# Later places for the small experts' ScalarE and VectorE work, between the weight chunks

## The diff under test

On ScalarE and VectorE the token tile is evacuated after chunk 0 and no longer ahead of it. In a small step on ScalarE `low_rows_y` moves from behind chunk 0 to behind chunk 2, `at_evac` from behind chunk 7 to behind chunk 5, and `y_store` from behind chunk 3 to behind chunk 6; a small expert's `gelu` moves from the end of its step to behind chunk 0 of the next one. In a large step `at_evac` stands behind chunk 6 and `y_store` behind chunk 4. On VectorE `swiglu` becomes `clip` and `gated`, and a small expert's `gated` stands behind chunk 0 of the next step. On TensorE the fold of y and the turning of the activations stand behind chunk 2 (before: behind chunks 1 and 3), in a large step the next tokens are turned behind the first down chunk, and the bias of the next expert waits for `sig_rdy` and `up_rdy` in place of `act_rdy`. No operation is added or dropped.

```diff
@@ -1871,28 +1871,27 @@
 
             def step(n, s, where, before, stored, small, small1, small2, nth=None, picked=None, yn=None):
 
-                xt_evac(n, by_place(n) if picked is None else picked, small)
-                for c in range(EARLY if yn is None else 0, 4):
+                for c in range(EARLY if yn is None else 0, KT):
+                    if c == 1:
+                        xt_evac(n, by_place(n) if picked is None else picked, small)
+                        if small1:
+                            gelu(n - 1, None, nth)
+                        if yn is None:
+                            act.wait_ge(gmt_mm, 1)
+                            s_.activation(gmT[0:3 * E, :], ps[0:3 * E, 6, :], ACT.Copy).then_inc(gmt_rdy, 1)
+                    if c == 3 and small2:
+                        low_rows_y(s, before(CHUNKS - 1), stored)
+                    if c == (6 if small else 7):
+                        at_evac(n - 1, small1)
+                    if c == (7 if small2 else 5) and yn is not None:
+                        y_store(yn, s, before(CHUNKS - 1), stored, folded=nth - 1 if small2 else None)
                     split_hi(act, where(c))
-                    if c == 0 and small2:
-                        low_rows_y(s, before(CHUNKS - 1), stored)
-                    if c == 1 and yn is None:
-                        act.wait_ge(gmt_mm, 1)
-                        s_.activation(gmT[0:3 * E, :], ps[0:3 * E, 6, :], ACT.Copy).then_inc(gmt_rdy, 1)
-                if yn is not None:
-                    y_store(yn, s, before(CHUNKS - 1), stored, folded=nth - 1 if small2 else None)
-                for c in range(4, KT):
+                for c in range(KT, CHUNKS):
+                    if c == CHUNKS - 1 and small:
+                        low_rows(where(KT - 1))
                     split_hi(act, where(c))
-                at_evac(n - 1, small1)
-                for c in range(KT, CHUNKS - 1):
-                    split_hi(act, where(c))
-                if small:
-                    low_rows(where(KT - 1))
-                    split_hi(act, where(CHUNKS - 1))
-                    gelu(n, where(KT - 1), nth)
-                else:
+                if not small:
                     gelu(n, where(KT - 1))
-                    split_hi(act, where(CHUNKS - 1))
 
             at_step = lambda n: lambda c: place(n, c)
 
@@ -1911,7 +1910,7 @@
             with act.Fori(3, SMALLS + 1) as m:
                 for s in range(2):
                     step(2 * m + s, s, lambda c: lap(m, s, c), lambda c: lap(m, s, c - CHUNKS), m - 1,
-                         s == 1, s == 0, s == 1, m, yn=2 * m + s - 2)
+                         s == 1, s == 0, s == 1, m if s else m - 1, yn=2 * m + s - 2)
             for n in range(2 * SMALLS + 2, E):
                 fixed_step(n, n // 2 - 1)
             def first_row(t):
@@ -2174,7 +2173,7 @@
                 link(v.tensor_tensor(gm, gm, maskb, ALU.mult))
                 v.tensor_tensor(gm, gm, gsum[:].unsqueeze(2).to_broadcast([P, TT, E]), ALU.mult).then_inc(gm_rdy, 1)
 
-            def swiglu(n, gu_end, folded=None):
+            def clip(n, gu_end, folded=None):
                 rows = P if folded is None else TWO
                 if folded is None:
                     wait_used(dve, gu_end)
@@ -2182,10 +2181,17 @@
                     dve.wait_ge(fold_mm, 2 * folded - 1)
                 v.tensor_scalar(two(act_b[0:rows, :]), ps[0:rows, 2:4, :], 1.0 - LIMIT, 1.0 + LIMIT, ALU.max, ALU.min
                                 ).then_inc(up_rdy, 1)
+
+            def gated(n, small=False):
+                rows = TWO if small else P
                 dve.wait_ge(sig_rdy, n + 1)
                 dve.wait_ge(up_rdy, n + 1)
                 v.scalar_tensor_tensor(out=act_b[0:rows, :], in0=sig_b[0:rows, :], scalar=sat[0:rows, 0:1],
                                        in1=act_b[0:rows, :], op0=ALU.min, op1=ALU.mult).then_inc(act_rdy, 1)
+
+            def swiglu(n, gu_end):
+                clip(n, gu_end)
+                gated(n)
 
             def turned_lo(n, ev_sem, hi_part, lo_part, lo_sem, small):
                 dve.wait_ge(ev_sem, n + 1)
@@ -2251,16 +2257,27 @@
                     tail_gates(n - 4)
 
             def step(n, where, small, small1, nth=None, done=0, side=0):
-                x_lo(n, small)
                 for c in range(KT):
+                    if c == 1:
+                        x_lo(n, small)
+                        if small1:
+                            gated(n - 1, True)
+                    if c == 7 and not small:
+                        a_lo(n - 1, small1)
                     if c >= done:
                         split_lo(dve, where(c))
                     beside(side, c)
-                a_lo(n - 1, small1)
+                if small:
+                    a_lo(n - 1, small1)
                 for c in range(KT, CHUNKS - 1):
                     split_lo(dve, where(c))
-                swiglu(n, where(KT - 1), nth if small else None)
-                split_lo(dve, where(CHUNKS - 1))
+                if small:
+                    split_lo(dve, where(CHUNKS - 1))
+                    clip(n, None, nth)
+                else:
+                    clip(n, where(KT - 1))
+                    split_lo(dve, where(CHUNKS - 1))
+                    gated(n)
 
             at_step = lambda n: lambda c: place(n, c)
             def tail_rows():
@@ -2534,24 +2551,29 @@
 
             def step(n, s, where, nxt, yn, halves, small, small1, small2, small_next, nth=None, last=False):
 
-                pe.wait_ge(act_rdy, n)
+                pe.wait_ge(sig_rdy, n)
+                pe.wait_ge(up_rdy, n)
                 bias(n, halves, small)
                 pe.wait_ge(xt_lo, n + 1)
-                for c in range(4):
+
+                def turn_next():
+                    if nxt is not None:
+                        xt(n + 1, 1 - s, nxt, small_next)
+                    if last:
+                        tail_turn()
+
+                for c in range(KT):
                     gate_up(where(c), c, small)
-                    if c == 1 and small2:
-                        fold_y(s, nth - 1)
-                at_turn(n - 1, small1)
-                for c in range(4, KT):
-                    gate_up(where(c), c, small)
+                    if c == 2:
+                        if small2:
+                            fold_y(s, nth - 1)
+                        at_turn(n - 1, small1)
                     if c == 4 and yn is None:
                         pe.wait_ge(onehots, 2)
                         tokens(block_p, block_t, ps[:, 7, S // 2:S // 2 + NB])
                 pe.wait_ge(at_lo, n)
-                if nxt is not None:
-                    xt(n + 1, 1 - s, nxt, small_next)
-                if last:
-                    tail_turn()
+                if small:
+                    turn_next()
                 if yn is not None:
                     pe.wait_ge(y_ev, yn)
                 else:
@@ -2559,8 +2581,11 @@
                     pe.wait_ge(tok_rdy, 2)
                 for c in range(4):
                     down(where(KT + c), c, small1)
-                    if c == 0 and small:
-                        fold(nth)
+                    if c == 0:
+                        if small:
+                            fold(nth)
+                        else:
+                            turn_next()
 
             def tail_turn():
                 pe.wait_ge(tail_g, TOPK + 2 * TT)
```

## What the kernel has to compute

```python
def moe_ffn(h, router_w, router_b, w_gu, b_gu, w_down, b_down):
    ...
    def expert_block(args):
        x_blk, e = args
        gu = x_blk @ w_gu[e] + b_gu[e]                      # 128x1024 @ 1024x2048
        gate = jnp.minimum(gu[:, :D_FF], SWIGLU_LIMIT)
        up = jnp.clip(gu[:, D_FF:], -SWIGLU_LIMIT, SWIGLU_LIMIT)
        act = (up + 1.0) * (gate * jax.nn.sigmoid(SWIGLU_ALPHA * gate))
        return act @ w_down[e] + b_down[e]                  # 128x1024 @ 1024x1024

    yb = lax.map(expert_block, (xb, block_e)).reshape(rows, D)
    y = jnp.zeros((N, D), h.dtype).at[stok].add(yb[dest] * sg[:, None].astype(h.dtype))
```

## Where the time went without the edit

| what | value |
|---|---|
| time, median of 3 runs | 1574.99 us (1573.71 to 1575.59) |
| the profiled execution's own time | 1574.38 us |
| its span | 1572.6 us |
| TensorE busy over the span | 1451.9 us, 92% |
| VectorE busy | 1325.1 us, 84% |
| ScalarE busy | 1024.4 us, 65% |
| from 1000 to 1100 us: TensorE, VectorE, ScalarE busy | 93.59, 88.84, 82.66 us |
| from 1000 to 1100 us: granted clock, DMA share, DMA rate | 1.00, 0.98, 378 GB/s |

### Its profile

The page is one execution under the profiler, slowest core; times in us unless marked ns, Lnnn a source line. Parts: engine busy times, 40 slices in busy tenths (PEclk is TensorE's granted clock), DMA queues, the critical chain, the costliest instruction groups (busy, mean ns, idle before and its releaser), DMA issues.

```text
span 1572.6 us, 21827 instructions
## 1 busy us (share of the span) xinstructions
PE 1451.9 (92%) x7973; PEld 1077.2 (68%) x7973; DVE 1325.1 (84%) x1081; ACT 1024.4 (65%) x848; POOL 236.4 (15%) x239
## 2 busy tenths in 40 slices
PE   4999989998889989899999989898999989899996
PEld 3674468666668767676777767676777767676773
DVE  6987666487989989898897989898897989889887
ACT  4332333344557877778786877778687877778672
POOL 4343031001040101111010101101010101100070
PEclk9999999997999999999999999999999999999998
DMA  9788520216679999999999999999999999999992
GB/s 363 268 314 331 123 96 29 73 74 231 260 283 371 422 399 368 377 377 371 373 401 376 391 382 383 380 374 390 369 388 377 384 376 383 373 384 379 373 372 93
DMA packets 88518, 504.50 MB, mean 321 GB/s; under 512 B 11264, under 2 KB 12592, under 8 KB 37136
## 3 DMA queue, kind: packets, MB, share of 16 engines
q1 hardware_dynamic: 74256, 454.11, 74.6%
q0 software_dynamic: 9376, 35.13, 6.8%
q10 hardware_dynamic: 4832, 14.51, 2.4%
HBM read 473.84 MB, written 29.88 MB: 320 GB/s over the span
## 4 chain that ended last, share of the span: by engine, by line
PE 66%; DVE 17%; ACT 6%; issue 5%; DMA 3%; POOL 1%; ACTq 1%; SPq 0%; DVEq 0%; POOLq 0%
PE ps L2478 35%; DVE w_lo L1646 10%; PE ps L2491 9%; ACT w_hi L1640 4%; PE ps L2451 2%; PE ps L1462 2%; PE ps L1390 2%; PE ps L1376 2%; PE ps L1382 2%; PE ps L1379 1%; DMA Wt<-in_ada_w 1%; PE ps L1384 1%; DVE aTl L2196 1%; PE ps L2513 1%; PE ps L2574 1%
## 5 line engine op out<-in xcount | busy, mean ns | idle before, releaser
L1646 DVE TENSOR_TENSOR w_lo<-w_raw,w_hi 128x2048 fp32r<-128x2048 f32 x384 | 862.2, 2284 | 119.5 <-ACT w_hi L1640 119.3
L1640 ACT ACTIVATE w_hi<-w_raw 128x2048 fp32r<-128x2048 f32 x384 | 722.6, 1912 | 153.0 <-PE ps L2478 139.4
L2491 PE MATMUL ps<-w_hi,xTh 128*128 128x512 f32 x448 | 195.5, 436 | 50.5 <-DVE w_lo L1646 47.4
L2478 PE MATMUL ps<-w_hi,xTh 128*128 128x512 f32 x576 | 230.0, 399 | 9.3 <-DVE w_lo L1646 7.1
L2478 PE MATMUL ps<-w_lo,xTh 128*128 128x512 f32 x576 | 226.0, 392 | 0.0
L1693 POOL TENSOR_TENSOR carried<-iotaE 128x1 f32<-128x1 f32 x64 | 57.3, 895 | 991.7 <-PE ps L2451 839.8
L2491 PE MATMUL ps<-w_lo,xTh 128*128 128x512 f32 x448 | 185.7, 414 | 0.0
L2491 PEld LDWEIGHTS ps<-w_hi,xTh 128*128 128x128 f32 x448 | 89.2, 199 | 104.0 <-DVE w_lo L1646 79.9
L2478 PE MATMUL ps<-w_hi,xTl 128*128 128x512 f32 x576 | 155.9, 393 | 0.0
L2478 PEld LDWEIGHTS ps<-w_hi,xTh 128*128 128x128 f32 x576 | 108.7, 189 | 40.0 <-DVE w_lo L1646 7.5
L2478 PEld LDWEIGHTS ps<-w_hi,xTl 128*128 128x128 f32 x576 | 109.3, 190 | 23.4
(11 more groups left out here) (479 smaller groups left out, 1955.5 us busy)
## 6 DMA issues: line engine op xcount, KB each, us to landing
w_raw<-in_moe_w_gu SPq DMA_DIRECT2D x256, 1024.0 KB, 6.9
w_raw<-in_moe_w_down SPq DMA_DIRECT2D x128, 1024.0 KB, 7.0
Wt<-in_ada_w SPq DMA_DIRECT2D x10, 1024.0 KB, 4.9
y_rows<-Wt POOLq DMA_DIRECT2D x1, 9728.0 KB, 28.6
Wt<-in_ada_w SPq DMA_DIRECT2D x16, 512.0 KB, 11.6
Wt<-in_w_in SPq DMA_DIRECT2D x4, 2048.0 KB, 10.6
y_rows<-R ACTq DMA_DIRECT2D x16, 512.0 KB, 7.2
R<-in_ada_w SPq DMA_DIRECT2D x6, 1024.0 KB, 8.5
```

What stands on the lines that cost most here:

```text
L1640: nc.scalar.activation(w_hi[:, at[-1] % HI_SLOTS, :], w_raw[:, at[-1] % RAW_SLOTS, :], ACT.Copy).then_inc(hi_rdy, 1)
L1646: nc.vector.tensor_tensor(w_lo[:, s, :], w_raw[:, s, :], w_hi[:, at[-1] % HI_SLOTS, :].bitcast(F32), ALU.subtract).then_inc(lo_rdy, 1)
L2478: ins = mm(ps[:, bank0 + c, :], x[:, k, :], w[:, 512 * (banks * i + c):512 * (banks * i + c) + 512], start=(first and i == 0 and x is xh a ...
L2491: ins = mm(ps[:, bank0 + c, :], xt2[:, k, :], w[:, 512 * (banks * i + c):512 * (banks * i + c) + 512], start=(first and i == 0 and part == 0),
```

## On the chip

The kernel now needs 4.1% less time.

| | before | after |
|---|---|---|
| time, median of 4 runs each | 1575.29 us | 1512.73 us (1508.51 to 1514.86) |
| ratio after to before | | 0.9594, 95% interval 0.9561 to 0.9627 |
| span of the profiled execution | 1572.6 us | 1513.0 us |
| from the first small y store to the last, 13 pairs | 914.63 us | 859.62 us |
| mean of a pair | 70.36 us | 66.12 us |

The kernel is 62.6 us faster. Of the 59.6 us between the two profiled spans, 55.0 lie in the 13 pairs of a large and a small expert between the stores of the first and the last small expert (914.63 less 859.62), 5.2 behind them (80.8 less 75.6 us), and ahead of them the new kernel takes 0.6 us more. The store itself stands three chunks later in its step in the new kernel, which lengthens the stretch ahead and shortens the one behind, so of the last two numbers only the sum of 4.6 us can be read.

The account below looks back on a forecast made before the run. TensorE was taken as the busiest engine, held up in small steps by ScalarE's queue order. 3 us over 14 pairs is 42 us, less about a quarter leaves 32: 1575 - 32 = 1543 us, range 1528 to 1566 us.

Parts of the forecast that it names:

- two copies blocking ScalarE's queue: Small step: low rows of y wait 3.1 us, two y stores 4.7 us, with high parts behind them that could be ready.
- The 3 us a pair for TensorE's waits: Small step: 3 of the 3.9 us that TensorE waits for low parts of chunks were expected to go.
- VectorE's slower pace on small chunks: Small step: the rest of TensorE's 3.9 us wait stays, since a small chunk costs VectorE more than TensorE.
- Each of these copies behind one to three more chunks, when its input should be ready: ScalarE's queue, small step: the later places let VectorE start the step with its lead intact; no work added or removed.
- counter-case: DMA at share 0.98 already the limit, later turned tiles add 0.3 us per pair: 1579 us; chance of slower 0.06.
- The quarter taken off for late loads: Weight loads: a pair 3 us shorter needs 395 GB/s, near the top, so about a quarter of 42 us comes back.
- 42 less 10, or 32 us: Whole kernel: 3 us a pair over 14 pairs is 42 us; less about a quarter for late loads leaves 32 us.

## Afterwards

### Why the prediction was wrong

The forecast was 1543 us with a range of 1528 to 1566; the kernel took 1512.7 us. The direction and the place were right, the size was half of what came. Two steps carry most of the miss: 10 us taken off for loads that would arrive late, where no load was waited for, and TensorE's clock, put at nothing, which gave 11 us. A pair below is a large and a small expert, one after the other, and the small step is the small one's; an undisturbed pair is one without a fall of the clock.

**The main cause, two copies blocking ScalarE's queue: right.** In the small step the copy of y's low rows stood directly behind chunk 0 and waited 3.1 us for the last down chunk, and the store of y waited for the fold, 1.6 us at full clock and 3.1 us where the clock had fallen (the forecast added the two to 4.7 us, but a pair has only one of them; its sum doesn't use the number). The high parts of the next chunks stood behind them, VectorE had nothing to subtract, and TensorE stood still for 2.6 and 1.3 us. This is the main cause of the gain: with these two copies and their fold moved and nothing else, the old kernel took 1500.9 us against 1574.2, more than the whole change gave, and with the three put back the changed kernel took 1559.7 us. The store alone gave 27 of these 73 us (1547.2 us).

**The 3 us a pair for TensorE's waits: right in sum by luck, wrong in its parts.** An undisturbed pair went from 69.33 to 66.08 us, 3.25 us. But the copies of y alone bring 4.9 us (64.45), more than the 3.9 us that TensorE's matmuls visibly waited, and an early copy, told next, takes 1.6 back. Between the later chunks of the small step the weight loads stood idle for about 0.5 us each time, which the list of waits books under them and not under the matmuls (6.9 us waited for low parts before, 2.1 with the copies of y moved). The forecast left 0.9 us a pair to VectorE's slower pace on small chunks. With its lead intact VectorE hardly holds TensorE back: TensorE was busy for all but 0.54 of 64.47 us.

**"Each of these copies behind one to three more chunks, when its input should be ready": right for the copies of y, and the one copy that moves the other way was overlooked.** In the small step the change moves the copy of the turned activations from behind chunk 7 to behind chunk 5; the forecast priced turned tiles only as later ones, at 0.3 us a pair in its counter-case. There ScalarE waited 1.8 us for TensorE to turn them, and TensorE then waited 1.5 us for the low part of chunk 7. With this copy alone put back behind chunk 7, the changed kernel took 1492.3 us, a ratio of 0.9455 where the whole change has 0.9594.

**The quarter taken off for late loads: wrong, 10 us.** The forecast read a DMA share of 0.98 as nearly full. In the changed kernel the same engines moved 402 to 411 GB/s, more than the 395 of the forecast, and ScalarE waited for no load in any of the 13 pairs. The share alone did not say how much faster the loads could go. The limit was near all the same: in the two kernels that were faster still, at 411 to 416 GB/s in most pairs, ScalarE did wait for loads, 7.0 us over the 13 pairs with the copies of y moved alone and 16.4 us in the fastest one. The Trainium skill, in "DMA: Bandwidth & Descriptors", section Specifications, gives 435 GB/s as the ceiling of the way into SBUF. In the experts' part of all eight profiled kernels the highest stretch of 5 us had 434 GB/s, so there the traces agree; one stretch ahead of the experts read 441.

**TensorE's clock: left out, 11 us.** In the old kernel the granted clock fell to 1.2 GHz, a granted clock of 0.50, nine times between 640 and 1430 us. These stretches of the old kernel show one such case (columns: us, then busy time of TensorE, weight loads, VectorE, ScalarE, GpSimd, granted clock, DMA share, GB/s):

```profile
640.00:645.00 5.00, 2.43 (x9) 1.67 (x10) 2.79 (x2) 4.98 (x4) 0.00 (x0) 0.97 1.01 419
645.00:650.00 5.00, 5.00 (x15) 3.29 (x14) 3.90 (x2) 1.80 (x2) 0.00 (x0) 0.69 0.91 347
646.00:648.00 2.00, 2.00 (x6) 1.22 (x4) 2.00 (x2) 0.00 (x0) 0.00 (x0) 0.50 1.03 426
```

TensorE is busy for 2.43 us of the first and gets 0.69 in the second and 0.50 in the third, though it is busy there without a gap. What a fall costs is seen at the eight matmuls of chunk 1 in two small steps of the old kernel (start, length, what; PE is TensorE), the first without a fall and the second with one:

```profile
1066.21 2.14 PE ps L2491 x8
...
1135.54 3.22 PE ps L2491 x8
```

Adding matmuls in the standstill, with nothing moved, took all these falls away and brought the mean pair from 70.36 to 69.49 us and the kernel from 1574.2 to 1563.3. The Trainium skill, in "TensorE: Matmul & The Clock Gate", part 1, says that an idle array gets 1.2 GHz and a busy one 2.4; the traces agree on the two levels, with 0.50 behind a standstill and 1.00 in all 13 pairs once it was filled or gone.

**The sum.** Forecast were 42 less 10, or 32 us. In the profiled executions the 13 pairs gave 55.0 us, of which 11.3 are the clock's by the run with filled standstill and 43.7 the waits'; 4.6 us more lie outside these pairs. There the old kernel has the fourteenth small step, which the forecast had counted among its 14 pairs, and a single wait of TensorE of 4.2 us for a gathered token tile, which is gone in the changed kernel; how the 4.6 us split was not measured. From 32 to 59.6 us, then, 10 are the late loads that did not come, 11.3 the clock, 4.6 the part outside the pairs and 1.7 the waits in the pairs (43.7 against 42). The strongest counter-case, that the DMA engines were already the limit, fell: TensorE's waits did not turn into waits for weights, and the kernel became faster.

### What to carry to other kernels

On an engine that works in written order, a copy belongs behind as much ready work as its input needs, no earlier: ask for each one what it waits for and what stands behind it. Moving several at once hides that one of them is wrong; here the whole change gave 62.6 us, and with one copy left in its old place it would have been about 86 (1492.3 against 1578.1 us measured beside it, a ratio of 0.9455). When TensorE stands still, price the clock as well as the wait, and read the DMA engines as the limit only where somebody waits for a load.

### What the runs showed of the hardware

- A standstill of 2.6 us was followed by a fall of the granted clock in most pairs but not in all: in the old kernel nine times in the stretch of 13 pairs, and those nine pairs took 70.2 to 71.8 us against about 69.3. With the standstill at 0.42 us and one of 1.3 us left in the same step, no pair had a fall.
- The DMA engines' mean share hardly moved while their rate did: 0.98 at 377 GB/s, 1.01 at 405, 1.02 at 416 over a pair. ScalarE waited for no load in the changed kernel's pairs, at 402 to 411 GB/s, and for some in the two kernels that had 411 to 416 in most pairs.
- GpSimd's issue of the gather of token rows took 0.98 us (median of 30) before and 2.81 us after, and GpSimd's busy time in a pair rose from 7.6 to 13.7 us, with the same instructions. It lies off the chain. The kernels built on the old order of VectorE had 7.6 to 8.1 us in an inner pair, those on the new order 11.9 to 14.4; that what VectorE executes at that moment is the reason was not tried.
